# Moving VectorE's norm products of the second token half ahead of work that waits for ScalarE

**Profiler page.** How to read it: one execution, slowest core, us unless ns; L and a number is a source line. 1 busy time by engine, 2 the same in 40 slices (tenths; PEclk the granted TensorE clock), 3 DMA queues, 4 the chain that set the end, 5 groups by cost and what they waited for, 6 DMA issues and landing times.

```text
span 2944.9 us, 57701 instructions; the slowest of 8 cores (2935.2 to 2944.9 us)
## 1 busy us (share of the span) xinstructions
PE 2800.1 (95%) x21024; PEld 1370.1 (47%) x21024; DVE 1328.6 (45%) x2263; ACT 1546.8 (53%) x1971; POOL 146.3 (5%) x282
## 2 busy tenths in 40 slices
PE   1899999999999999999999999999999999999998
PEld 0455544444455544444445554444444555444443
DVE  0675444531276444443146635444216654545322
ACT  2698852431279974253048897234206888624311
POOL 0000000000010000000000000000001000000000
PEclk9999999999999999999999999999999999999999
DMA  9365254354465453433446525444334751243442
GB/s 192 94 118 108 50 101 79 72 83 75 68 137 95 96 93 69 89 70 73 78 94 132 91 68 107 74 77 80 72 72 105 126 102 51 51 79 72 82 76 72
DMA packets 80748, 259.09 MB, mean 88 GB/s; under 512 B 21600, under 2 KB 30944, under 8 KB 61536
## 3 DMA queue, kind: packets, MB, share of 16 engines
q0 software_dynamic: 50912, 207.18, 41.5%
q1 hardware_dynamic: 29568, 48.23, 4.6%
HBM read 420.59 MB, written 41.94 MB: 157 GB/s over the span
## 4 chain that ended last, share of the span: by engine, by line
PE 86%; DVE 5%; ACT 3%; issue 3%; SPq 1%; DMA 1%; DVEq 0%; ACTq 0%
PE psall L899 15%; PE psall L886 14%; PE psall L832 11%; PE psall L748 9%; PE psall L707 8%; PE psall L802 6%; PE psall L842 6%; PE psall L870 4%; PE psall L642 3%; PE psall L813 2%; PE psall L702 2%; SPq L1545 1%; PE psall L594 1%; PE psall L792 1%; DMA xT_s<-xT 1%
## 5 line engine op out<-in xcount | busy, mean ns | idle before, releaser
L1015 ACT ACTIVATE pring<-psall,sm_s 128x1024 bf16<-128x1024 f32 x480 | 524.2, 1118 | 91.6 <-PE psall L707 84.4
L886 PE MATMUL psall<-hT_s,wring 128*128 128x512 bf16 x2048 | 454.9, 384 | 14.3 <-ACT hT_s L951 14.0
L899 PE MATMUL psall<-arena,wring 128*128 128x512 bf16 x2048 | 452.5, 379 | 0.0
L1012 ACT ACTIVATE pring<-psall 128x1024 bf16<-128x1024 f32 x384 | 390.4, 1024 | 54.2 <-PE psall L707 49.3
L748 PE MATMUL psall<-arena,pring 128*128 128x65 bf16 (+1 forms) x6912 | 408.8, 204 | 7.9 <-issue 3.2
L748 PEld LDWEIGHTS psall<-arena,pring 128*128 128x128 bf16 x6912 | 347.2, 98 | 147.1 <-issue 55.2
L832 PE MATMUL psall<-hT_s,wring 128*128 128x512 bf16 x1536 | 362.8, 379 | 0.0
L934 ACT ACTIVATE sqb<-xT_s 128x512 bf16<-128x512 f32 x144 | 89.7, 626 | 498.0 <-DVE xT_s L1404 443.7
L707 PE MATMUL psall<-arena 64*128 64x256 bf16 (+1 forms) x2560 | 339.9, 314 | 11.2 <-ACT pring L1012 6.2
L886 PEld LDWEIGHTS psall<-hT_s,wring 128*128 128x128 bf16 x2048 | 202.2, 99 | 265.1 <-issue 31.1
L1071 ACT ACTIVATE rf<-psall,sm_s 128x512 f32<-128x512 f32 x192 | 131.9, 687 | 356.8 <-PE psall L832 356.7
(11 more groups left out here) (108 smaller groups left out, 2360.5 us busy)
## 6 DMA issues: line engine op xcount, KB each, us to landing
wring<-w_ff POOLq DMA_DIRECT2D x64, 1024.0 KB, 9.0
wring<-w_mod POOLq DMA_DIRECT2D x48, 1024.0 KB, 13.6
wring<-w_gb POOLq DMA_DIRECT2D x48, 768.0 KB, 7.8
wring<-w_qkv POOLq DMA_DIRECT2D x28, 1024.0 KB, 9.4
nv<-stage SPq DMA_DIRECT2D x72, 256.0 KB, 2.3
nkT<-stage SPq DMA_DIRECT2D x72, 256.0 KB, 2.4
wring<-w_o POOLq DMA_DIRECT2D x8, 1024.0 KB, 9.3
nf<-rbx POOLq DMA_DIRECT2D x16, 448.0 KB, 13.0
```

Of the source, the lines that this page charges most:

```text
L886: mm = pe.matmul(bank(("F", l, j, h)), wv[:, k, j % 4 * 128:(j % 4 + 1) * 128], hT[:, k, h * 512:(h + 1) * 512], start=k == 0, stop=k == 7)
L899: mm = pe.matmul(bank(("E", l, c, h)), wv[:, j, :], arena[:, j * 1024 + h * 512:j * 1024 + (h + 1) * 512], start=j == 0, stop=j == 31)
L1012: act.activation(out=pring[:, i % NP, :, :], in_=ps[:, 2 * (i % 2):2 * (i % 2) + 2, :], func=AF.Exp, scale=0.125).then_inc(EXP.sem, EXP.do ...
L1015: act.activation(out=pring[:, i % NP, :, :], in_=ps[:, 2 * (i % 2):2 * (i % 2) + 2, :], func=AF.Exp, bias=smc("mb", st.col), scale=0.125). ...
```

**Old kernel.**

| | before |
|---|---|
| median of 3 runs (lowest to highest) | 2944.93 us (2941.69 to 2945.61) |
| profiled execution, its own time | 2945.96 us |
| profiled execution, span of the slowest core | 2944.9 us |
| spans of all 8 cores | 2935.2 to 2944.9 us |
| TensorE (PE) busy | 2800.1 us (95%) |
| VectorE (DVE) busy | 1328.6 us (45%) |
| ScalarE (ACT) busy | 1546.8 us (53%) |
| share of PE in the chain that ended last | 86% |
| TensorE's granted clock, mean by core | 0.992 to 0.995 |

**Computes.**

```python
def rmsnorm(x, g):
    xf = x.astype(jnp.float32)
    y = xf * lax.rsqrt(jnp.mean(xf * xf, axis=-1, keepdims=True) + EPS)
    return (y * g.astype(jnp.float32)).astype(x.dtype)

def sq_relu_mlp(h, w1, w2):
    return jnp.square(jax.nn.relu(h @ w1)) @ w2

# in every layer (DEPTH = 4, D_MODEL = 1024, D_FF = 4096), for prompts and samples alike:
h = rmsnorm(xs, g_norm1[l]) * (1.0 + ms[1]) + ms[0]
qa, ka, va, qb, kb, vb, qc, kc, vc, gates = project(h, w_in[l], b_gate[l])   # h @ w_in, split
...
xs = xs + ms[2] * merge(oa, ob, oc, gates, w_branch_a[l], w_branch_b[l], w_branch_c[l], w_out[l])
h2 = rmsnorm(xs, g_norm2[l]) * (1.0 + ms[4]) + ms[3]
xs = xs + ms[5] * sq_relu_mlp(h2, w_ff1[l], w_ff2[l])
```

**Change tried.** The head's table `XN_AT` (after which tile VectorE makes which products of h = 1) has products 1, 2, 4, 5 and 7 one tile earlier, and ScalarE's affine steps, which follow the same table one tile later, move with it; the separate affine behind the value group 3 goes away. In the MLP VectorE makes the eight products before the squares 2, 3 and 4 (four, two, two) instead of two behind each of the squares 2 to 5. ScalarE's order in the MLP is as before, and the arithmetic is the same.

```diff
-XN_AT = {2: (0,), 3: (1,), 4: (2, 3), 5: (4,), 6: (5, 6), 7: (7,)}
+XN_AT = {2: (0, 1), 3: (2,), 4: (3, 4), 5: (5,), 6: (6, 7)}
...
                     act.activation(out=V_heads("B", 4 * t, 8), in_=bank(name).rearrange("p (a c) -> p a c", c=64),
                                    func=AF.Identity).then_inc(EVA.sem, EVA.done(name))
-                if n == ("V", "A", 3):
-                    for k in XN_AT[7]:
-                        act_affine(act, l, 0, k, 1)
...
         def dve_ffn(dve, l):
             for n, (j, h) in enumerate(F_ORDER):
+                for k in {2: (0, 1, 2, 3), 3: (4, 5), 4: (6, 7)}.get(n, ()):
+                    dve_xnorm(dve, l, 1, k, 1)
                 dve.wait_ge(EVA.sem, EVA.at("F", l, j, h))
                 dve.tensor_tensor(out=arena[:, j * 1024 + h * 512:j * 1024 + (h + 1) * 512], in0=rf[:, n % 4, :],
                                   in1=rf[:, n % 4, :], op=ALU.mult).then_inc(HRD.sem, HRD.done(("F", l, j, h)))
-                if 2 <= n < 6:
-                    dve_xnorm(dve, l, 1, 2 * n - 4, 1)
-                    dve_xnorm(dve, l, 1, 2 * n - 3, 1)
```

**Estimate beforehand.** The prediction took TensorE as the bound, busy in nine tenths or more of nearly every slice, with only its gaps recoverable. Its terms, 14.0 + 5 - 2 = 17 us saved, gave 2928 us, range 2922 to 2937 us.

**After the run.** The kernel now needs 0.93% less time.

| | before | after |
|---|---|---|
| time, undisturbed runs | 2941.69, 2944.93 and 2945.61 us | 2916.34 and 2917.15 us |
| ratio after to before, 95% interval | | 0.9907 [0.9878, 0.9936] |
| spans of the 8 cores, profiled execution | 2935.2 to 2944.9 us | 2907.2 to 2915.3 us |
| mean granted clock by core | 0.992 to 0.995 | 0.996 to 0.998 |
| PE busy, slowest core | 2800.1 us | 2789.2 us |

(In some executions of every kernel here one die or both ran at a lower clock from end to end; the times and ratios here leave them out.)

The account below looks back on a forecast made before the run.

Parts of the forecast that it names:

- The chain of waits in the MLP: MLP's first projection: ScalarE's affines wait for VectorE's late products; early products end TensorE's waits, last affine about 580.2 us.
- The value of that wait: MLP's first projection: removing TensorE's listed idle time before these matmuls saves 14.0 us over four layers.
- the sum: Whole kernel: 14.0 us from the MLP plus 5 from the head less 2 for rotations, 17 us saved.
- The head: Head's projection: products one tile earlier remove TensorE's wait, 5 us saved, against 2 us lost to later rotations.
- removed waits: Head: TensorE's wait for the last affine goes, 1.3 us in each of four layers, taken as 5 us.
- delayed rotations: Head: an extra product and an earlier affine delay rotations by some 0.5 us a layer, 2 us lost.
- The rival that did not come: Head: denser products delay cosine and rotation work over 5 us a layer; time near 2950 us; slower given 0.02.

**Why the direction was right and the size too small.**

**The main cause.** The kernel is 28 us faster because TensorE no longer waits in the MLP for the second half's normalised tokens, and its clock no longer falls to 1.2 GHz with these waits. With the MLP part of the change alone the kernel took 2919.4 us (ratio 0.9916), with the head part alone 2941.8 us (0.9991, interval up to 1.0002). In the trace of the slowest core the stretch of the MLP's first projection took 116.7 to 117.7 us a layer before and 110.9 us after, 25.2 us in all.

**The chain of waits in the MLP: right.** The prediction held that VectorE's pairs of products, each behind a square that waits for ScalarE, keep ScalarE idle, and that early products remove TensorE's wait. The loop is: relu on ScalarE, square on VectorE, two products, then two affines on ScalarE, with ScalarE idle for 1.49 us before each of four pairs. After the change the first four products come in one block of 2.50 us under a relu, ScalarE idles 0.32 us, and the last affine ends at 580.7 us; 580.2 was forecast. TensorE's wait there went from 14.0 us to nothing.

**The value of that wait: the step that failed.** The prediction started from the sentence that only TensorE's gaps can be recovered, and took 14.0 us, the idle time that the page lists before these matmuls, as all that the stall costs. It cost 25.2 us, of which 7.9 us lay in time in which TensorE counted as busy:

- Its own length was 17.3 us. With the kernel before and extra matmuls in the stall, so that TensorE was busy while the useful work waited just as long, the stretch was 115.27 us a layer against 110.94 us without a stall. The page counts a gap from the modelled end of a matmul. That end comes 0.38 us after its start, while unbroken matmuls start every 0.216 us (110.94 us for 512 of them and the two of the square sums), so each restart hides 0.16 us more. The four gaps of layer 0 (0.63, 0.33, 2.41 and 0.33 us) make 3.70 us, and four times 0.16 us brings that to 4.3 us, an estimate from these rows, against 115.27 - 110.94 = 4.33 us measured.
- The slow clock that came with it was 7.9 us. In the kernel before, the granted clock was 0.57 in the four microseconds after layer 0's stall, with 11 matmuls where 20 fit, and it fell in or right behind the stall in each layer on each of the eight cores. After the change, with the MLP part alone, and with the stall filled by matmuls, it fell in this stage on no core. The filled stall holds up the useful work as long as the open one, so it is TensorE's idleness that brought the clock down, and not the place in the layer. The Trainium skill, "TensorE: Matmul & The Clock Gate", section "What's actually happening", says that the clock passes at half or full rate by how busy TensorE has been recently; the granted clocks here agree (0.57 behind the open stall, 1.00 behind the filled one).

The sign of it stood on the page before the change. The MLP's matmuls had a mean of 384 ns where matmuls of the same shape, with no wait before them, had 379 ns, as those of the second MLP matrix:

```profile
L899 PE MATMUL psall<-arena,wring 128*128 128x512 bf16 x2048 | 452.5, 379 | 0.0
```

2048 times 5 ns is about 10 us, near the 11 us that the sum left out. The page's columns add up to the whole: the busy time fell by 10.9 us and the idle time by 14.3 us, 25.2 us together. Of the 10.9 us, 7.9 are the slow clock; the rest is mostly what the restarts hide (sixteen times 0.16, about 2.6 us by the estimate above).

**The head: right in kind, and near in size.** The prediction took 5 us of removed waits less 2 us of delayed rotations. The waits at the head's projection went from 9.5 to 4.4 us, the opening one of layer 0, which stays. Waits of the rotations rose from 0.8 to 2.0 us, by 1.2 us and not 2. The head became 0.6 to 1.4 us shorter in each of layers 1 to 3 on every core; in layer 0 its length moved by -2.1 to +0.8 us, which tells little. With the head part alone, 2.7 us are not told apart from zero; put on top of the MLP part it took the time from 2919.4 to 2916.7 us (three and two executions, which do not overlap).

**The rival that did not come.** It was held possible that the denser products push back the cosine and sine work so far that TensorE waits for banks and the kernel ends near 2950 us. The head shows 1.2 us more wait for rotations and no wait for banks.

**What is not settled.** Attention stages of the same work differ by 1 to 3 us from run to run and from core to core, with clock dips in some of them. Beside two dips in layer 0 that both kernels have, the slowest core had three of them before and one after; whether the change has a part in that is open. The four attention stages together took 3.1 us less on the slowest core and 1.6 us less in the mean of the eight cores (1111.6 to 1110.0).

**What to carry to other kernels.**

- Price a stall of a dense stretch of matmuls by what the stretch would take without it, not by the idle time that the page lists: here 14 us of listed idle time were worth 25 us. Filling the stall with matmuls on unused data tells the two parts of the price apart. A mean duration of the matmuls above that of the same shape elsewhere (384 against 379 ns), and a granted clock under 1.00 right behind the stall, show that the clock is part of the price.
- When an engine serves a critical consumer and a pipelined one in program order, put the work for the critical one ahead of the instruction that waits on another engine. Not every piece has to move: with the last two of the eight products left in their old place the kernel took 2917.4 us, as with the whole change (2916.7 us).

**What the runs showed of the hardware.**

- A stall of some 5 us in which TensorE did three single matmuls, with no gap over 2.41 us in the idle column, brought the granted clock down in all 32 cases (four layers, eight cores), and again in all 32 with the head part of the change alone; in layer 0 of the slowest core it was 0.57 over the four microseconds behind it. A matmul then took up to 634 ns where it takes 379 ns.
- Single gaps of 1.13 to 2.00 us in the head were never followed by a lower clock (89 cases), and gaps of 2.05 to 3.18 us in four cases of seven. In an attention stage with small matmuls a gap of 1.32 us was followed by one.
- Matmuls on unused data, put into the MLP's stall, kept the clock at 1.00 and shortened that stage from 116.4 to 117.9 us a layer to 115.3 us, although TensorE did more. The whole kernel took 2940.9 us, ratio 0.999 [0.998, 1.0], which is hardly told apart from no change.
- 512 matmuls of 512 columns with their weight loads, and two more for the square sums, took 110.93 to 110.94 us in every layer on every core, once no wait broke them: 0.216 us each.
